# Order of the products in projections and in the ways out and down: by turns over two PSUM banks

## The chip, the cores and the metric

The kernel runs on one core of a Trainium2 chip. The metric is the device time of one execution in microseconds, the median of several runs; lower is better.

## The reference

Two networks run one after the other, in float32, on 256 tokens of width 1024. The first has two layers; each is a half-weighted SwiGLU feed-forward (inner width 2816), a mixing sublayer (retention with 4 heads beside forgetting attention with 8 heads, both gated and summed), and a second feed-forward. The second network takes the result and 256 context tokens: two layers of attention (windowed with sinks, then differential) and a mixture of 16 experts with two experts for each token.

```python
def swiglu(h, w_in, w_out):
    gu = h @ w_in
    a, b = gu[..., :D_FF], gu[..., D_FF:]
    return (jax.nn.silu(a) * b) @ w_out
...
rq, rk, rv, rg, fq, fk, fv, ff, gate_r, gate_f = split_cols(h @ w_in)
merged = sigmoid(gate_r) * y_ret + sigmoid(gate_f) * y_fox        # then @ w_out
...
for e in range(N_EXPERTS):
    y = (silu(h @ w_gate[e]) * (h @ w_up[e])) @ w_down[e]
    out = out + gates[:, e:e + 1] * y
```

Nearly all the work is products of a token matrix with a large weight matrix that is read once.

## The kernel before

**How a product is made.** Each float32 operand is split into a high part of type fp32r and the rest. For the weights, ScalarE writes HI from the landed tile RAW (L309), and VectorE writes LO = RAW - HI (L323, with a gain L325). The activations are transposed, and split likewise (L445 on ScalarE, L449 on VectorE, into FR). One k-slice of 128 then takes three products into the same sum: high by HI, high by LO, low by HI.

**Tiles and banks.** A token tile has 128 rows, its sum stands in one PSUM bank of 512 columns, and a bank is one of eight (PS0 to PS7). A stage hands them out in rotation (`Banks.take`). `freed[b]` lists the events that end the reading of a bank's last sum, and `pe_free` (L364) makes TensorE wait for them before the bank is opened again.

**Weight parts.** A weight chunk of 1 MB is cut into parts of 1024 columns' worth (SUB): two k-slices of 512 columns, four of 256, all eight of 8, or one k-slice of the full width 1024. HI and LO have five slots each; a slot is filled again when TensorE has used the part that was in it (`used m`).

**The three places.** `pe_gemm` (L368) multiplies one part after another for all token tiles. For a part it goes through the tiles, and for each tile through the part's k-slices (L381 to L383). `pe_proj` calls it for a whole projection: twice with four k-slices for 512 columns, once with eight for fewer. It is called for two tiles in the feed-forwards and the mixing sublayers (`ffn`, `mix`), for four in the attentions of the second network (`qa p0`, `qa p1`, `qb p3` to `qb p5`; two in `qb p1`), and for one in the experts (gate and up, 512 of the 1808 k-slice steps). `pe_ffn_out` (L585) is the way out of a feed-forward: two tiles by two halves of 512 columns, four banks. `pe_down` (L2140) is an expert's way down: one tile, two halves, two banks. `pe_by_tile` and `pe_ffn_end` do the same sums a whole tile at a time, and the change leaves them alone.

**Who reads the sums.** In a feed-forward ScalarE makes silu of a tile's first half (L651) and VectorE multiplies it with the second (L686). In `mix` VectorE rotates `rq` and `rk` (L1125 to L1129), ScalarE copies `rv`, `fq`, `fk`, `fv` (L1005), and VectorE gates and adds the branches (L1263 to L1267). In the attentions of the second network VectorE rotates tiles 0 and 1 of queries and keys (L1493, L1496), with GpSimd adding the two parts, and ScalarE copies tiles 2 and 3 (L1647, L2734) and all values (L1652, L2729). The reader of tile t waits for the event `name t`, which the last product of the tile raises.

**What sets the order.** Each engine's program is written out in full, in order; waits are on counting semaphores (class `Count`), and the same wait is issued once (`Waits`). Loads go out on SyncE's queue as RAW slots come free.

Of the kernel before, what the change touches and what calls it, by code (L numbers as in the profile page):

```python
# [125 lines left out]
def build(nc, A, out, consts, decay, known):  # L126

    with ExitStack() as ctx:
# [5 lines left out]
        def count(name):  # L134
            counts[name] = Count(ctx.enter_context(nc.semaphore(name)), None if known is None else known[name])
            return counts[name]
# [17 lines left out]
        PS = [ctx.enter_context(nc.psum_tensor(f"PS{i}", [P, 512], F32)) for i in range(8)]  # L154
# [5 lines left out]
        pe, act, dve, pool = (count(n) for n in ("pe_done", "act_done", "dve_done", "pool_done"))  # L160
# [56 lines left out]
        def tile(x, t):  # L217
            return x[:, :, t * P:(t + 1) * P]

        def half_of(t, v):  # L220
            return t[:, 512 * v:512 * v + 512]
# [8 lines left out]
        def plan(name, w, k0, nk, c0, ncol, gain, whole=False):  # L230
            n, ks, mine = len(chunks), max(1, SUB // ncol), []
            chunks.append((w, k0, nk, c0, ncol, gain))
            for k in range(0, nk, ks):
                mine.append(len(parts))
                if whole:
                    whole_parts.add(len(parts))
                else:
                    splits.append(len(parts))
                parts.append((n, k, min(ks, nk - k)))
            span.append((mine[0], mine[-1]))  # L240
            of.setdefault(name, []).extend(mine)
            return mine
# [18 lines left out]
        def halves_at(m):  # L261
            n, _, nk = parts[m]
            i = turn_of(m) % NSPLIT
            return (X[:, i, 0:nk * chunks[n][4]].rearrange("p (k c) -> p k c", k=nk) for X in (HI, LO))
# [99 lines left out]
        def pe_free(q, b):  # L364
            for c, event in freed[b]:
                q.wait_ge(*c.at(event))

        def pe_gemm(e, q, name, w, k0, nk, c0, ncol, xh, xl, tiles, banks, first, last, gain=None):  # L368
            for m in plan(name, w, k0, nk, c0, ncol, gain):
                _, k, kk = parts[m]  # L370
                hi, lo = halves_at(m)
                q.wait_ge(*lo_done.at(m))
                for i, t in enumerate(tiles):
                    b = banks[i]
                    if first and k == 0:
                        pe_free(q, b)
                    o = PS[b][:, 0:ncol]
                    for j in range(kk):
                        h, ll = tile(xh, t)[:, k + j, :], tile(xl, t)[:, k + j, :]
                        end = last and k + j == nk - 1  # L380
                        e.matmul(o, h, hi[:, j, :], start=first and k + j == 0, stop=False)  # L381
                        e.matmul(o, h, lo[:, j, :], start=False, stop=False)  # L382
                        x = e.matmul(o, ll, hi[:, j, :], start=False, stop=end)  # L383
                    if end:
                        x.then_inc(*pe.up(f"{name} {t}"))
                    elif i == len(tiles) - 1:
                        x.then_inc(*pe.up())
                pe.also(f"used {m}")

        def pe_proj(e, q, name, w, c0, ncol, xh, xl, tiles, banks, gain=None):  # L390
            if ncol > 256:
                pe_gemm(e, q, name, w, 0, 4, c0, ncol, xh[:, 0:4, :], xl[:, 0:4, :], tiles, banks, True, False, gain)
                pe_gemm(e, q, name, w, 4, 4, c0, ncol, xh[:, 4:8, :], xl[:, 4:8, :], tiles, banks, False, True, gain)
            else:
                pe_gemm(e, q, name, w, 0, 8, c0, ncol, xh, xl, tiles, banks, True, True, gain)
# [189 lines left out]
        def pe_ffn_out(e, q, s, w_out, j):  # L585
            c0, pc = BLOCKS[j]
            gh, gl = ffn_gt[j % 2]
            for t in range(2):
                q.wait_ge(*dve.at(f"{s} gT {j}{t} lo"))
            if j == 5:  # L590
                pe_ffn_end(e, q, s, w_out, c0, gh, gl)
                pc = 0
            for k0 in range(0, pc // P, 2):
                for m in plan(f"{s} out {j}", w_out, c0 // P + k0, 2, 0, D, None):
                    k = k0 + parts[m][1]
                    hi, lo = halves_at(m)
                    q.wait_ge(*lo_done.at(m))
                    first = j == 0 and k == 0
                    for t in range(2):
                        a, b = tile(gh, t)[:, k, :], tile(gl, t)[:, k, :]  # L600
                        for h in range(2):
                            if first:
                                pe_free(q, 4 + 2 * t + h)
                            o = PS[4 + 2 * t + h][:, :]
                            hh, ll = half_of(hi[:, 0, :], h), half_of(lo[:, 0, :], h)
                            e.matmul(o, a, hh, start=first, stop=False)  # L606
                            e.matmul(o, a, ll, start=False, stop=False)  # L607
                            x = e.matmul(o, b, hh, start=False, stop=False)  # L608
                    x.then_inc(*pe.up(f"used {m}"))
            pe.also(f"{s} out {j}")  # L610

        def pe_ffn_end(e, q, s, w_out, c0, gh, gl):

            mine = plan(f"{s} out 5", w_out, c0 // P, 2, 0, D, None)
            for t in range(2):
                for m in mine:
                    hi, lo = halves_at(m)
                    q.wait_ge(*lo_done.at(m))
                    a, b = tile(gh, t)[:, parts[m][1], :], tile(gl, t)[:, parts[m][1], :]
                    for h in range(2):  # L620
                        o, hh, ll = PS[4 + 2 * t + h][:, :], half_of(hi[:, 0, :], h), half_of(lo[:, 0, :], h)
                        e.matmul(o, a, hh, start=False, stop=False)
                        e.matmul(o, a, ll, start=False, stop=False)
                        x = e.matmul(o, b, hh, start=False, stop=m == mine[1])
                        if m == mine[1]:
                            x.then_inc(*pe.up(f"{s} y {t}{h}"))
                        elif t == 1 and h == 1:
                            x.then_inc(*pe.up())
                    if t == 1:
                        pe.also(f"used {m}")  # L630
# [1509 lines left out]
        def pe_down(e, q, name, w, xh, xl, banks):  # L2140
            for k0 in (0, 2):
                for m in plan(name, w, k0, 2, 0, D, None):
                    k = k0 + parts[m][1]
                    hi, lo = halves_at(m)
                    q.wait_ge(*lo_done.at(m))
                    for h in range(2):
                        if k == 0:
                            pe_free(q, banks[h])
                        o, hh, ll = PS[banks[h]][:, :], half_of(hi[:, 0, :], h), half_of(lo[:, 0, :], h)
                        e.matmul(o, xh[:, k, :], hh, start=k == 0, stop=False)  # L2150
                        e.matmul(o, xh[:, k, :], ll, start=False, stop=False)
                        x = e.matmul(o, xl[:, k, :], hh, start=False, stop=k == 3)  # L2152
                        if k == 3:
                            x.then_inc(*pe.up(f"{name}{h} 0"))
                        elif h == 1:
                            x.then_inc(*pe.up())
                    pe.also(f"used {m}")
# [827 lines left out]
```

## Time and profile before

| | |
|---|---|
| median of 3 runs | 2555.15 us (2549.94 to 2559.95) |
| profiled execution, first to last instruction | 2546.8 us |
| TensorE busy | 2319.3 us (91%), 11288 products |
| VectorE busy | 1628.4 us (64%) |
| ScalarE busy | 1325.1 us (52%) |
| DMA | mean 226 GB/s |
| mean granted TensorE clock | 0.961 |

The profiled execution's own time is known as its span; the runs' median is 8.35 us (0.3%) above it. In rows of the trace, start and length are in microseconds from the start of the span; "[1.27 <-DVE SC L1129]" says that the engine stood idle for 1.27 us and that the write of SC in line 1129 on VectorE ended the wait. PE is TensorE, DVE VectorE, ACT ScalarE. The lengths of products are modelled and overlap; the distance between their starts is what one costs.

### The profile page before, as it was taken

How to read it: one execution, taken by the hardware profiler on the slowest of the kernel's cores; microseconds unless marked ns; L12 is line 12 of the kernel's file. 1: busy time of each engine (PE TensorE's matmuls, PEld its weight loads, DVE VectorE, ACT ScalarE, POOL GpSimd, SP SyncE). 2: the span in 40 equal slices, each digit the busy share in tenths (PEclk: the TensorE clock that was granted, in tenths of full speed). 3: DMA queues.
4: the chain of work that ended last, by engine and by line, in shares of the span. 5: the costliest groups of instructions: out<-in, count | busy, mean ns of one | idle time of the engine just before them, and what ended most of it. 6: DMA issues, size and time to landing. Idle time of an engine off the chain costs nothing. (4 is left out here: it accounts for less than half of the span.)

```text
span 2546.8 us, 28830 instructions
## 1 busy us (share of the span) xinstructions
PE 2319.3 (91%) x11288; PEld 1860.0 (73%) x11288; DVE 1628.4 (64%) x2345; ACT 1325.1 (52%) x2009; POOL 153.9 (6%) x146
## 2 busy tenths in 40 slices
PE   8998989999999999999999997999958975999984
PEld 6887767888788777888776674787846854788862
DVE  5556355555655635655644677998886377889952
ACT  5555445555555535554424423777843251788840
POOL 0001000000000100000000000111022000011101
PEclk9999999999999989999999997999979997999997
DMA  7765475576576544568522447999973304899993
GB/s 264 259 211 191 153 279 176 188 248 235 197 248 239 184 173 147 174 231 301 211 83 88 146 183 295 351 377 369 365 277 99 101 1 149 316 364 362 351 339 120
DMA packets 177693, 575.79 MB, mean 226 GB/s; under 512 B 20101, under 2 KB 28741, under 8 KB 145808
## 3 DMA queue, kind: packets, MB, share of 16 engines
q1 hardware_dynamic: 152832, 502.97, 55.9%
q10 hardware_dynamic: 14064, 52.63, 5.2%
q0 software_dynamic: 10656, 18.29, 2.1%
q8 instruction: 91, 1.49, 0.2%
q14 instruction: 50, 0.41, 0.0%
HBM read 538.69 MB, written 55.67 MB: 233 GB/s over the span
## 5 line engine op out<-in xcount | busy, mean ns | idle before, releaser
L323 DVE TENSOR_TENSOR LO<-RAW,HI 128x1024 fp32r<-128x1024 f32 x558 | 660.6, 1223 | 201.4 <-ACT HI L309 200.0
L309 ACT ACTIVATE HI<-RAW 128x1024 fp32r<-128x1024 f32 x558 | 571.0, 1055 | 367.1 <-PE PS L383 192.1
L381 PE MATMUL PS<-HI,FR 128*128 128x512 f32 (+2 forms) x1808 | 697.0, 386 | 25.4 <-DVE FR L449 6.5
L383 PE MATMUL PS<-HI,FR 128*128 128x512 f32 (+2 forms) x1808 | 690.4, 382 | 0.0
L382 PE MATMUL PS<-LO,FR 128*128 128x512 f32 (+2 forms) x1808 | 689.5, 381 | 0.0
L309 ACT ACTIVATE HI<-RAW,SM 128x512 fp32r<-128x512 f32 (+2 forms) x576 | 361.0, 681 | 276.5 <-PE PS L383 157.1
L325 DVE SCALAR_TENSOR_TENSOR LO<-RAW,SM,HI 128x512 fp32r<-128x512 f32 (+2 forms) x576 | 379.1, 710 | 195.7 <-ACT HI L309 195.5
L381 PEld LDWEIGHTS PS<-HI,FR 128*128 128x128 f32 x1808 | 344.4, 190 | 95.8 <-issue 11.0
L383 PEld LDWEIGHTS PS<-HI,FR 128*128 128x128 f32 x1808 | 344.0, 190 | 65.9
L382 PEld LDWEIGHTS PS<-LO,FR 128*128 128x128 f32 x1808 | 344.3, 190 | 62.6
L449 DVE TENSOR_TENSOR FR<-PS,FR 128x512 fp32r<-128x512 f32 x224 | 144.3, 677 | 143.4 <-ACT FR L445 143.1
L445 ACT ACTIVATE FR<-PS 128x512 fp32r<-128x512 f32 x224 | 122.7, 587 | 206.1 <-PE PS L426 201.1
L426 PE MATMUL PS<-CN,SC 128*128 128x128 f32 x1056 | 156.6, 285 | 59.3 <-DVE SC L2762 25.2
L426 PEld LDWEIGHTS PS<-CN,SC 128*128 128x128 f32 x1056 | 133.1, 164 | 105.8 <-issue 38.4
L411 PE MATMUL PS<-HI,FR 128*128 128x512 f32 x336 | 138.2, 411 | 28.2 <-DVE FR L449 11.5
L412 PE MATMUL PS<-LO,FR 128*128 128x512 f32 x336 | 135.2, 402 | 0.0
L413 PE MATMUL PS<-HI,FR 128*128 128x512 f32 x336 | 135.0, 402 | 0.0
L608 PE MATMUL PS<-HI,FR 128*128 128x512 f32 x320 | 124.6, 389 | 0.0
L606 PE MATMUL PS<-HI,FR 128*128 128x512 f32 x320 | 124.5, 389 | 0.0
L607 PE MATMUL PS<-LO,FR 128*128 128x512 f32 x320 | 124.5, 389 | 0.0
L2150 PE MATMUL PS<-HI,FR 128*128 128x512 f32 x256 | 105.1, 410 | 10.2 <-DVE FR L449 6.0
L2152 PE MATMUL PS<-HI,FR 128*128 128x512 f32 x256 | 101.0, 395 | 0.0
(309 smaller groups left out, 2237.0 us busy)
## 6 DMA issues: line engine op xcount, KB each, us to landing
RAW<-in_w_ffn_in SPq DMA_DIRECT2D x88, 1024.0 KB, 5.2
RAW<-in_w_gate SPq DMA_DIRECT2D x68, 1024.0 KB, 7.5
RAW<-in_w_up SPq DMA_DIRECT2D x68, 1024.0 KB, 7.1
RAW<-in_w_down SPq DMA_DIRECT2D x64, 1024.0 KB, 7.2
RAW<-in_w_ada SPq DMA_DIRECT2D x48, 1024.0 KB, 5.0
RAW<-in_w_ffn_out SPq DMA_DIRECT2D x44, 1024.0 KB, 4.9
RAW<-in_w_in SPq DMA_DIRECT2D x44, 1024.0 KB, 5.0
YD<-CN ACTq DMA_DIRECT2D x32, 1024.0 KB, 5.5
```

What stands on the lines that cost most here:

```text
L309: e.activation(HI[:, i % NSPLIT, c], raw_of(j)[:, c], ACT.Copy, scale=1.0 if g is None else g).then_inc(*hi_done.up())
L323: e.tensor_tensor(LO[:, i % NSPLIT, c], raw_of(j)[:, c], hi, ALU.subtract).then_inc(*lo_done.up())
L325: e.scalar_tensor_tensor(LO[:, i % NSPLIT, c], raw_of(j)[:, c], g, hi, ALU.mult, ALU.subtract).then_inc(*lo_done.up())
L381: e.matmul(o, h, hi[:, j, :], start=first and k + j == 0, stop=False)
L382: e.matmul(o, h, lo[:, j, :], start=False, stop=False)
L383: x = e.matmul(o, ll, hi[:, j, :], start=False, stop=end)
L411: e.matmul(o, h, hi[:, j, :], start=r == 0, stop=False)
L412: e.matmul(o, h, lo[:, j, :], start=False, stop=False)
L413: x = e.matmul(o, ll, hi[:, j, :], start=False, stop=r == 7)
L426: x = e.matmul(PS[b][:, k * P:k * P + P], s, ident, start=True, stop=True, is_transpose=True)
L449: e.tensor_tensor(dst, turned(name, m), hi.bitcast(F32), ALU.subtract).then_inc(*dve.up(f"{name} lo"))
L608: x = e.matmul(o, b, hh, start=False, stop=False)
```

## The change

In `pe_gemm` the loop over the k-slices of a part is now outside and the loop over tiles inside: for a k-slice, high by HI for every tile, then high by LO for every tile, then low by HI for every tile. All tiles' banks are waited for ahead of the first product. In `pe_ffn_out` and `pe_down` the two halves take turns in the same way. The same products are issued, with the same operands, into the same banks. `pe_gemm` with one tile keeps its order.

```diff
@@ pe_gemm
-                for i, t in enumerate(tiles):
-                    b = banks[i]
-                    if first and k == 0:
-                        pe_free(q, b)
-                    o = PS[b][:, 0:ncol]
-                    for j in range(kk):
-                        h, ll = tile(xh, t)[:, k + j, :], tile(xl, t)[:, k + j, :]
-                        end = last and k + j == nk - 1
-                        e.matmul(o, h, hi[:, j, :], start=first and k + j == 0, stop=False)
-                        e.matmul(o, h, lo[:, j, :], start=False, stop=False)
-                        x = e.matmul(o, ll, hi[:, j, :], start=False, stop=end)
-                    if end:
-                        x.then_inc(*pe.up(f"{name} {t}"))
-                    elif i == len(tiles) - 1:
-                        x.then_inc(*pe.up())
+                if first and k == 0:
+                    for i in range(len(tiles)):
+                        pe_free(q, banks[i])
+                for j in range(kk):
+                    opens, end = first and k + j == 0, last and k + j == nk - 1
+                    for i, t in enumerate(tiles):
+                        e.matmul(PS[banks[i]][:, 0:ncol], tile(xh, t)[:, k + j, :], hi[:, j, :], start=opens, stop=False)
+                    for i, t in enumerate(tiles):
+                        e.matmul(PS[banks[i]][:, 0:ncol], tile(xh, t)[:, k + j, :], lo[:, j, :], start=False, stop=False)
+                    for i, t in enumerate(tiles):
+                        x = e.matmul(PS[banks[i]][:, 0:ncol], tile(xl, t)[:, k + j, :], hi[:, j, :], start=False, stop=end)
+                        if end:
+                            x.then_inc(*pe.up(f"{name} {t}"))
+                        elif i == len(tiles) - 1 and j == kk - 1:
+                            x.then_inc(*pe.up())
@@ pe_ffn_out (pe_down likewise)
-                            e.matmul(o, a, hh, start=first, stop=False)
-                            e.matmul(o, a, ll, start=False, stop=False)
-                            x = e.matmul(o, b, hh, start=False, stop=False)
+                            e.matmul(o[h], a, hh[h], start=first, stop=False)
+                        for h in range(2):
+                            e.matmul(o[h], a, ll[h], start=False, stop=False)
+                        for h in range(2):
+                            x = e.matmul(o[h], b, hh[h], start=False, stop=False)
```

## Rows read from the trace of the kernel before

**Rows 1.** The page, part 1: busy us, share, instructions.
```profile
PE 2319.3 (91%) x11288; PEld 1860.0 (73%) x11288; DVE 1628.4 (64%) x2345; ACT 1325.1 (52%) x2009; POOL 153.9 (6%) x146
```
**Rows 2.** The page, part 5: first products of a projection and of a way out.
```profile
L381 PE MATMUL PS<-HI,FR 128*128 128x512 f32 (+2 forms) x1808 | 697.0, 386 | 25.4 <-DVE FR L449 6.5
...
L606 PE MATMUL PS<-HI,FR 128*128 128x512 f32 x320 | 124.5, 389 | 0.0
```
**Rows 3.** Waits of TensorE: us in total, times, longest.
```profile
PE PS L381 <- ACT SC L1005: 5.6, 4, 1.4
PE PS L758 <- DMA RAW<-in_w_ada: 5.5, 6, 1.7
...
PE PS L381 <- DVE SC L1129: 3.2, 4, 1.3
```
**Rows 4.** Timeline of TensorE, a way out: start, length.
```profile
100.02 0.39 PE L607 MATMUL PS<-LO,FR 128*128 128x512 f32 x1
100.25 0.39 PE L608 MATMUL PS<-HI,FR 128*128 128x512 f32 x1
100.47 0.39 PE L606 MATMUL PS<-HI,FR 128*128 128x512 f32 x1
```
**Rows 5.** Timeline of TensorE, a projection where tile 1 follows tile 0.
```profile
108.63 0.39 PE L383 MATMUL PS<-HI,FR 128*128 128x512 f32 x1
108.86 0.39 PE L381 MATMUL PS<-HI,FR 128*128 128x512 f32 x1
```
**Rows 6.** Timeline of TensorE, `mix0 rv`: first products of tiles 0 and 1.
```profile
234.58 0.47 PE L381 MATMUL PS<-HI,FR 128*128 128x512 f32 x1 [0.34 <-DVE SC L1129]
...
237.46 0.50 PE L381 MATMUL PS<-HI,FR 128*128 128x512 f32 x1 [1.27 <-DVE SC L1129]
```
**Rows 7.** Timeline of ScalarE, ahead of `mix0 fv`.
```profile
248.72 1.27 ACT L1005 ACTIVATE SC<-PS,SM 128x512 f32<-128x512 f32 x2
```
**Rows 8.** Timeline of TensorE: `qa p0` tile 0, `qa p1` tile 1.
```profile
1300.09 0.47 PE L381 MATMUL PS<-HI,FR 128*128 128x512 f32 x1 [0.99 <-ACT SC L1652]
...
1325.66 0.50 PE L381 MATMUL PS<-HI,FR 128*128 128x512 f32 x1 [0.90 <-DVE SC L1496]
```
**Rows 9.** Timeline of ScalarE, last copy ahead of `qa p0` tile 3.
```profile
1302.36 0.41 ACT L1652 ACTIVATE SC<-PS 128x256 f32<-128x256 f32 x1
```
**Rows 10.** Timeline of TensorE: `qb p3` and `p4` tile 1, `p5` tile 0.
```profile
1972.32 0.50 PE L381 MATMUL PS<-HI,FR 128*128 128x512 f32 x1 [1.11 <-DVE SC L1496]
...
1996.42 0.50 PE L381 MATMUL PS<-HI,FR 128*128 128x512 f32 x1 [0.23 <-DVE SC L1496]
...
2020.30 0.47 PE L381 MATMUL PS<-HI,FR 128*128 128x512 f32 x1 [1.43 <-ACT XC L2729]
```
**Rows 11.** Timeline of ScalarE: copies ahead of `qb p5`; the last value copy.
```profile
2020.48 1.15 ACT L2729 ACTIVATE SC<-PS 128x512 f32<-128x512 f32 x2
...
2042.38 0.60 ACT L2729 ACTIVATE SC<-PS 128x512 f32<-128x512 f32 x1 [0.76 <-PE PS L383]
```
**Rows 12.** Timeline of VectorE, end of a feed-forward's first block.
```profile
37.72 0.75 DVE L686 SCALAR_TENSOR_TENSOR SC<-PS,SM,SC 128x512 f32<-128x512 f32 x1 [1.23 <-PE PS L383]
...
39.08 0.75 DVE L686 SCALAR_TENSOR_TENSOR SC<-PS,SM,SC 128x512 f32<-128x512 f32 x1 [0.61 <-PE PS L383]
```
**Rows 13.** Timeline of VectorE, the last sums of `mix0`.
```profile
428.75 0.69 DVE L1265 TENSOR_TENSOR SC<-SC,PS 128x512 f32<-128x512 f32 x1 [1.19 <-PE PS L383]
```
**Rows 14.** Waits of ScalarE: us in total, times, longest.
```profile
ACT HI L309 <- DMA RAW<-in_w_down: 46.4, 43, 4.1
```
**Rows 15.** Timeline of TensorE: products after a longer wait.
```profile
2107.41 0.59 PE L411 MATMUL PS<-HI,FR 128*128 128x512 f32 x1 [3.19 <-DVE LO L323]
2107.80 0.63 PE L412 MATMUL PS<-LO,FR 128*128 128x512 f32 x1
2108.23 0.63 PE L413 MATMUL PS<-HI,FR 128*128 128x512 f32 x1
```
**Rows 16.** Busy time by stretch; the number after POOL's is the granted clock.
```profile
2107.00:2111.00 4.00, 3.59 (x12) 2.90 (x13) 1.58 (x2) 1.06 (x1) 0.00 (x0) 0.58 0.77 316
```

More of the change, by code:

```diff
@@ L600, in pe_ffn_out @@
                         a, b = tile(gh, t)[:, k, :], tile(gl, t)[:, k, :]
+                        o = [PS[4 + 2 * t + h][:, :] for h in range(2)]
+                        hh, ll = ([half_of(z[:, 0, :], h) for h in range(2)] for z in (hi, lo))
                         for h in range(2):
@@ L603, in pe_ffn_out @@
                                 pe_free(q, 4 + 2 * t + h)
-                            o = PS[4 + 2 * t + h][:, :]
-                            hh, ll = half_of(hi[:, 0, :], h), half_of(lo[:, 0, :], h)
-                            e.matmul(o, a, hh, start=first, stop=False)
-                            e.matmul(o, a, ll, start=False, stop=False)
-                            x = e.matmul(o, b, hh, start=False, stop=False)
+                            e.matmul(o[h], a, hh[h], start=first, stop=False)
[3 more added lines that the diff above has]
+                            x = e.matmul(o[h], b, hh[h], start=False, stop=False)
                     x.then_inc(*pe.up(f"used {m}"))
@@ L2145, in pe_down @@
                     q.wait_ge(*lo_done.at(m))
+                    o = [PS[banks[h]][:, :] for h in range(2)]
+                    hh, ll = ([half_of(z[:, 0, :], h) for h in range(2)] for z in (hi, lo))
                     for h in range(2):
@@ L2148, in pe_down @@
                             pe_free(q, banks[h])
[L2149 to L2152, printed above, removed]
+                        e.matmul(o[h], xh[:, k, :], hh[h], start=k == 0, stop=False)
+                    for h in range(2):
+                        e.matmul(o[h], xh[:, k, :], ll[h], start=False, stop=False)
+                    for h in range(2):
+                        x = e.matmul(o[h], xl[:, k, :], hh[h], start=False, stop=k == 3)
                         if k == 3:
```

## The prediction

> **What bounds the kernel now.** Begin with the busy shares on the page: TensorE 91%, VectorE 64%, ScalarE 52% [rows 1]. A busy share doesn't prove a bound, so read the groups of instructions next, for how many products the change reaches [rows 2], then who TensorE waits for [rows 3], and last the timeline of TensorE around the changed loops [rows 4 to 6]. There the reader sees products start every 0.23 us with nothing between them, and idle time only where a bank is still being read or a split part is late. So up to the experts TensorE's own stream is the path, and a microsecond put into it there moves the end by nearly one. The stalls to look for are short: VectorE's rotation (L1129) holds a projection back four times for 3.2 us in all, ScalarE's copy (L1005) four times for 5.6 us [rows 3].
>
> **The change, part by part.**
>
> *The products themselves.* Of 1808 k-slice steps in `pe_gemm` [rows 2], 512 are the experts' gate and up with one tile (2 layers by 16 experts by 2 matrices by 8 slices), where the order stays. The rest is (1808 - 512) x 3 = 3888 products; the ways out have 320 x 3 = 960 and the ways down 2 x 16 x 4 x 2 x 3 = 768. That makes 5616 that now change bank at every step. Does a product gain when its neighbour writes another bank? The kernel before has both cases side by side. In a way out L607 to L608 stay in a bank, 100.02 to 100.25, 0.23 us; L608 to L606 goes to the next bank, 100.25 to 100.47, 0.22 us [rows 4]. In a projection the step from the last product of tile 0 to the first of tile 1 is 108.63 to 108.86, 0.23 us [rows 5]. Changing the bank is worth nothing to within the 0.01 us that the rows resolve. Below, a product is 0.227 us. The weight loads don't shrink either: PEld has 11288 entries for 11288 products [rows 1], so even two neighbours with the same activations load them twice now. Bounds for this term: if each of the 5616 were paid only its 512 columns at the 2.4 GHz level, 0.2133 us, the gain would be 5616 x 0.0134 = 75 us; the rows say zero, and I take zero.
>
> The Trainium skill, page "TensorE: Matmul & The Clock Gate", section "Back-to-back issue gap", gives about 216 ns for such a product when nothing else is in the way; the trace has 227. Were the difference a same-bank penalty, it would be (by that page, an estimate) 62 us to win, but the bank change in the trace shows no such step.
>
> *Banks waited for ahead of the group.* Before, TensorE ran tile 0's products while tile 1's bank was still being read. Now it stands until the last bank is free, and those products come after. The loss is the time of the products that used to run ahead of that moment. Feed-forward projections and `gr`, `gf`, `w_o` show no wait inside a group in the timeline and cost nothing here. The places where a bank is late:
> - `mix` `rv`, two layers: tile 1 started at 237.46 after 1.27 us of waiting, 2.88 us after tile 0 [rows 6]. Six products ran before; 6 x 0.227 = 1.36. The rotation of `rk`'s tile 0 also begins a little later, some 0.1. 2 x 1.45 = 2.9.
> - `mix` `fv` and `ff`, two layers: the wait is for ScalarE's copy, and two copies take 1.27 us [rows 7], so the second bank is 0.58 to 0.64 later. 4 x 0.58 = 2.3.
> - `qa p0`: four banks; the last copy ends at 1302.36 + 0.41 = 1302.77, tile 0 started at 1300.09 [rows 8, 9]. Of these 2.7 us some 0.35 were waiting anyway. 2.35.
> - `qa p1`, `qb p3`, `qb p4`: tile 1's bank is (nearly) the last one, with waits of 0.90, 1.11 and 0.23 us [rows 8, 10]. Six products each, 1.36; in `p1` and `p4` the rotation ahead of it also slips 0.2 to 0.3 (next part). 1.7 + 1.3 + 1.5 = 4.5.
> - `qb p5`: the fourth bank is free at 2020.48 + 1.15 = 2021.63, tile 0 started at 2020.30 [rows 10, 11]. 1.35.
> Together 2.9 + 2.3 + 2.35 + 4.5 + 1.35 = 13.4 us.
>
> *Early tiles end late.* With two tiles and two k-slices in the last part, tile 0 used to be ready six products before tile 1; now it is one before, so 5 x 0.227 = 1.13 us later; with four tiles tile 0 is 15 products later, 3.4 us. Tile 1's (the last tile's) end stays. So its readers do two or four tiles' work after the end that they did in part before it. Mostly that is hidden: in a feed-forward's later blocks the way out of the block before (48 products, 10.9 us) lies between. It is not hidden here:
> - First block of each feed-forward (no way out to run yet): VectorE's two products start at 37.72 and 39.08 with idle time before each, 0.75 us long [rows 12]. Now the first starts at 38.85, the second at 39.57 instead of 39.08, and the transposes behind them slip by 0.5 to 0.6. 4 x 0.55 = 2.2.
> - End of `mix`: VectorE's chain of four operations on the last sums begins at 428.75 right on tile 0's end [rows 13] and runs without a gap, so all of it slips 1.13; TensorE's transposes wait for it. 2 x 1.13 = 2.3.
> - End of `qb`'s projections: ScalarE copied each tile as it came, the last at 2042.38 to 2042.98 [rows 11]. Now all four come at once, the first 0.68 us ahead of that 2042.38; four copies at 0.56 to 0.58 end at 2043.9. 0.95.
> - The end of `qa`'s projections 0.15, the end of the experts' last way down 0.2 in each of two layers (half 0 is two products, 0.45 us, later). The other ways down I take as hidden: ScalarE has idle time for weights beside each, 46.4 us in 43 waits [rows 14]. If that cover were gone it would be up to 32 x 0.45 = 14 us.
> Together 2.2 + 2.3 + 0.95 + 0.55 = 6.0 us.
>
> *The clock.* New idle times add to old ones: 0.34 + 2.88 = 3.2 us at each `rv`, 0.99 + 2.7 = 3.7 at `qa p0`, about 3 at `qb p3`. After a wait of 3.19 us the granted clock falls to its lower level, 1.2 GHz, for a while (mean 0.58 in these 4 us) and a product costs 0.43 us, for six products, 6 x 0.2 = 1.2 us [rows 15, 16]. Bounds 0 and 4 x 1.2 = 5; I take two of four, 2.4, the middle.
>
> Sum: 0 + 13.4 + 6.0 + 2.4 = 21.8 us on the profiled 2546.8 us. About 0.6 of it I expect to vanish where TensorE waits for ada weights a little later in `mix`, up to 1.7 us at a time [rows 3]. That leaves 21.2. The profiled span is 8.35 us under the median of the runs, so I add it to the median: 2555.15 + 21.2 = 2576.3, say 2576, 0.8% slower.
>
> **The rivals.**
> *A same-bank turnaround is won back (faster).* Its place is every one of the 5616 products. It decides from 21.2 us / 5616 = 3.8 ns a product: above that the kernel is not slower. The full price, -75 + 21, gives 2501. For it speaks only that 0.227 is above 0.2133; against it stand rows 4 and 5. 0.06.
> *The stalls are paid back behind.* A later wait of TensorE (for ada weights, gathered rows, split parts) shrinks by as much as the stream came late, and the readers' lag is absorbed. Only the stalls that nothing follows, some 9 us (`qa p0`, `p1` and `qb p3` to `p5`), would stay: 2564, within what can be told from no change. For it: such waits exist [rows 3, 14]. Against it: the stage that follows starts from TensorE's own output nearly everywhere. 0.18.
> *The clock pays more.* If each stall over 2.5 us loses the higher level for several times as long as in rows 15, say 4 us at each of five places, the time is 2576 + 18 = 2594. The Trainium skill, same page, section "A second HAM failure mode: psum-queue depth-cycling", tells of a kernel that went through PSUM banks each iteration, idled briefly between groups and lost the clock; here a group's products still follow one another densely, and only the waits named above are new. 0.12.
> *Forecast as worked out*, 2566 to 2584: 0.64.
>
> **How the numbers follow.** About 0.5% (12.8 us) is what a measurement of this kernel can tell from no change. Faster: 0.06. Same: 0.18 for the paid-back case, and a piece of the forecast's own low end, taken from it as 0.02, 0.20. Slower: the rest, 0.74. The range reaches down to the paid-back case and up to the clock's: 2561 to 2592. The forecast's own range is 2566 to 2584.
>
> **What would show each step.** In the profile after: starts of products 0.227 us apart in ways out and projections, as before. TensorE's wait ahead of `rv` near 3.2 us in one piece instead of 0.34 and 1.27; ahead of `fv` and `ff` 2.0 instead of 1.41; ahead of `qa p0` 3.7. No waits between tiles of a group. VectorE's two products at the end of a first block back to back. A feed-forward as a whole longer by 0.55 us only. The prediction is wrong if products start closer than 0.224 us in the changed loops, if the total of idle time ahead of L381 does not rise by some 13 us, or if a stage with no late bank (blocks 1 to 5 of a feed-forward) changes its length.

## The result, and the profile after

The changed kernel takes 2591.22 us (median of 4 runs, 2583.9 to 2598.09) against 2553.38 (2549.94 to 2559.95): ratio 1.0142, interval [1.0118, 1.0167], which is 36.3 us more, between 30.1 and 42.6. The direction was forecast and the range holds the time, close to its upper end. The size was not: 21.2 us were forecast, and the time is nearest to the rival "the clock pays more" (2594).

The profiled execution after is the slowest of its four runs (2598.09), and the span of the one before (2546.8) lies 6.6 us under the median. The difference of the two spans, 49.3 us, is therefore too large; sizes below come from ratios or from single places.

The page after, busy us, share and instructions, as in [rows 1]:

```profile
PE 2346.4 (90%) x11288; PEld 1876.5 (72%) x11288; DVE 1624.0 (63%) x2345; ACT 1322.6 (51%) x2009; POOL 155.8 (6%) x146
```

Same products and same loads, yet TensorE is busy 27 us longer with them. So not only waiting was added: some products became slower.

They did not become slower by their order. TensorE's timeline in a way out after (start, length, line; x2 is two products) starts two in 0.45 to 0.46 us, 0.227 each, as in [rows 4]:

```profile
99.09 0.62 PE L606 MATMUL PS<-HI,FR 128*128 128x512 f32 x2
99.55 0.61 PE L608 MATMUL PS<-LO,FR 128*128 128x512 f32 x2
100.00 0.62 PE L610 MATMUL PS<-HI,FR 128*128 128x512 f32 x2
```

And 150 us of feed-forward, where no bank is late, hold the same 721 products and are alike to the second decimal of TensorE's busy time. Busy time by stretch; columns as in [rows 16]: length, PE, PEld, DVE, ACT, POOL, granted clock, DMA share, GB/s. Before:

```profile
50.00:200.00 150.00, 148.91 (x721) 125.44 (x720) 82.96 (x113) 76.73 (x113) 0.00 (x0) 1.00 0.69 238
```

After:

```profile
50.00:200.00 150.00, 148.91 (x721) 125.48 (x720) 81.83 (x112) 76.81 (x114) 0.00 (x0) 1.00 0.69 240
```

What changed is at the late banks. TensorE's waits for a bank after (us in total, times, longest), all six rows:

```profile
PE PS L379 <- ACT SC L1007: 7.9, 4, 2.0
...
PE PS L379 <- DVE SC L1131: 6.7, 2, 3.4
...
PE PS L379 <- DVE SC L1498: 6.0, 2, 3.1
...
PE PS L379 <- ACT SC L1654: 3.8, 1, 3.8
...
PE PS L379 <- ACT SC L2734: 2.9, 1, 2.9
...
PE PS L379 <- ACT SC L2739: 2.0, 1, 2.0
```

Before there were the two rows in [rows 3] (5.6 and 3.2) and these:

```profile
PE PS L381 <- DVE SC L1496: 2.5, 4, 1.1
...
PE PS L381 <- ACT XC L2729: 1.4, 1, 1.4
...
PE PS L381 <- ACT SC L1652: 1.0, 1, 1.0
```

13.7 us became 29.3: 15.6 more, where 13.4 were forecast. By place the added wait is 3.5 at `rv` (forecast 2.9), 2.3 at `fv` and `ff` (2.3), 2.8 at `qa p0` (2.35), 5.4 at `qa p1`, `qb p3` and `p4` (4.5), 1.5 at `qb p5` (1.35).

Behind such a wait TensorE's timeline after looks like this. At `rv` (238.26) two products take 0.99 and 0.85 us instead of 0.45, until the speed returns at 241.57; `qb p3` keeps its speed (four products in 0.99 us) though it waited 3.12 us; `p4` loses it (four in some 1.8 us) after 1.97:

```profile
238.26 1.19 PE L379 MATMUL PS<-HI,FR 128*128 128x512 f32 x2 [3.37 <-DVE SC L1131]
239.25 1.05 PE L381 MATMUL PS<-LO,FR 128*128 128x512 f32 x2
...
240.95 0.78 PE L379 MATMUL PS<-HI,FR 128*128 128x512 f32 x2
241.57 0.62 PE L381 MATMUL PS<-LO,FR 128*128 128x512 f32 x2
...
2000.66 1.15 PE L379 MATMUL PS<-HI,FR 128*128 128x512 f32 x4 [3.12 <-DVE SC L1498]
...
2026.39 1.98 PE L379 MATMUL PS<-HI,FR 128*128 128x512 f32 x4 [1.97 <-ACT SC L2739]
```

The first 3.40 us behind each of the eleven waits after show how often that happens (the waits, in order: 3.37, 1.99, 1.99, 3.38, 1.99, 1.99, 3.82, 2.84, 3.12, 1.97, 2.90 us). TensorE is busy all through each; only its clock differs:

```profile
238.26:241.66 3.40, 3.40 (x9) 2.71 (x10) 3.40 (x4) 0.00 (x0) 2.24 (x2) 0.55 0.17 22
253.67:257.07 3.40, 3.40 (x11) 2.70 (x12) 1.42 (x2) 1.08 (x2) 0.00 (x0) 0.69 0.52 198
301.97:305.37 3.40, 3.40 (x20) 3.40 (x20) 0.00 (x0) 0.00 (x0) 0.00 (x0) 0.61 0.00 0
873.67:877.07 3.40, 3.40 (x8) 2.72 (x9) 3.40 (x4) 0.00 (x0) 2.25 (x2) 0.50 0.18 26
890.47:893.87 3.40, 3.40 (x15) 2.81 (x16) 1.41 (x2) 1.44 (x3) 0.00 (x0) 1.00 0.49 190
937.13:940.53 3.40, 3.40 (x18) 3.40 (x19) 0.00 (x0) 0.00 (x0) 0.00 (x0) 0.57 0.02 5
1320.33:1323.73 3.40, 3.40 (x9) 2.75 (x10) 3.37 (x5) 0.79 (x1) 0.10 (x1) 0.56 0.00 0
1347.49:1350.89 3.40, 3.40 (x9) 2.69 (x10) 0.92 (x1) 0.24 (x2) 2.05 (x1) 0.54 0.40 99
2000.66:2004.06 3.40, 3.40 (x15) 2.85 (x16) 3.12 (x2) 0.00 (x0) 2.03 (x1) 1.00 0.36 77
2026.39:2029.79 3.40, 3.40 (x8) 2.72 (x9) 3.14 (x2) 0.74 (x1) 2.06 (x1) 0.51 0.23 72
2054.68:2058.08 3.40, 3.40 (x15) 2.85 (x16) 1.23 (x1) 0.79 (x1) 0.00 (x0) 1.00 0.00 0
```

Eight of eleven fell towards the 1.2 GHz level. At a granted clock c, 3.40 x (1 - c) us are lost, 11.8 in all. Before, fourteen waits of 0.23 to 1.43 us stood there, and behind twelve of them the clock was 1.00; the two others, at `ff`:

```profile
295.65:299.05 3.40, 3.40 (x29) 3.40 (x29) 0.48 (x3) 0.44 (x1) 0.00 (x0) 0.94 0.00 0
922.39:925.79 3.40, 3.40 (x20) 3.40 (x21) 0.00 (x0) 0.43 (x1) 0.00 (x0) 0.63 0.02 5
```

That is 1.5 us. The clock thus costs 10.3 us more than before at these places alone, where 2.4 were forecast.

The falls at `ff` need no wait. In e11 (below) TensorE goes into `ff` without one, and in both layers the clock falls there as well, in the midst of products of 8 columns, whose starts go from 0.11 to 0.21 us apart (second layer):

```profile
912.90 0.25 PE L382 MATMUL PS<-LO,FR 128*128 128x8 f32 x1
...
913.12 0.35 PE L381 MATMUL PS<-HI,FR 128*128 128x8 f32 x1
913.34 0.35 PE L382 MATMUL PS<-LO,FR 128*128 128x8 f32 x1
```

So six of the eight falls are new (9.0 us); at `ff` the clock falls before and after, and sooner after (1.3 us).

Of the 27 us that TensorE is busier in this pair of profiles, the late banks explain 10.3. The rest is not traced to a place. Part of it is likely a difference between executions: e1, e2 and e6 (below), which are not slower than the kernel before, have 2329.1, 2325.5 and 2327.3 us of busy time, against 2319.3 in the profile before.

Tiles that used to end early end late at the places that were forecast. After a feed-forward's first block VectorE's two products stand back to back (1.41 us in one row, [rows 12] had them apart), and TensorE starts the next projection at 40.94. At the end of `mix` VectorE's last chain starts on the last sums, 1.97 us idle, and TensorE waits 0.84 and 0.23 for it where it waited 0.19:

```profile
39.06 1.41 DVE L688 SCALAR_TENSOR_TENSOR SC<-PS,SM,SC 128x512 f32<-128x512 f32 x2 [2.37 <-PE PS L383]
...
437.36 0.69 DVE L1267 TENSOR_TENSOR SC<-SC,PS 128x512 f32<-128x512 f32 x1 [1.97 <-PE PS L383]
```

```profile
40.94 0.70 PE L379 MATMUL PS<-HI,FR 128*128 128x512 f32 x2
...
438.83 1.09 PE L426 MATMUL PS<-CN,HB 128*128 128x128 f32 x8 [0.84 <-DVE HB L1269]
```

Before, the same projection started 0.64 us sooner (forecast 0.55):

```profile
40.30 0.48 PE L381 MATMUL PS<-HI,FR 128*128 128x512 f32 x1
```

### The profile page after: what moved, and what is told of

Read it like the earlier page. It is cut to its first block and busy times, and to the rows that moved or that the text cites. A ratio compares the mean times of both kernels' runs of the same rounds, so it can differ in the third digit from the quotient of the medians.

```text
span 2596.1 us, 28838 instructions
## 1 busy us (share of the span) xinstructions
PE 2346.4 (90%) x11288; PEld 1876.5 (72%) x11288; DVE 1624.0 (63%) x2345; ACT 1322.6 (51%) x2009; POOL 155.8 (6%) x146
## 5 line engine op out<-in xcount | busy, mean ns | idle before, releaser
L379 PE MATMUL PS<-HI,FR 128*128 128x512 f32 (+2 forms) x1808 | 591.1, 389 | 40.7 <-ACT SC L1007 7.9
L381 PE MATMUL PS<-LO,FR 128*128 128x512 f32 (+2 forms) x1808 | 582.8, 384 | 0.0
L383 PE MATMUL PS<-HI,FR 128*128 128x512 f32 (+2 forms) x1808 | 581.7, 383 | 0.0
L379 PEld LDWEIGHTS PS<-HI,FR 128*128 128x128 f32 x1808 | 339.9, 193 | 109.0 <-issue 31.8
L381 PEld LDWEIGHTS PS<-LO,FR 128*128 128x128 f32 x1808 | 341.9, 193 | 65.3
L383 PEld LDWEIGHTS PS<-HI,FR 128*128 128x128 f32 x1808 | 340.1, 192 | 66.4
L411 PE MATMUL PS<-HI,FR 128*128 128x512 f32 x336 | 139.2, 414 | 27.9 <-DVE FR L449 11.5
L412 PE MATMUL PS<-LO,FR 128*128 128x512 f32 x336 | 135.9, 404 | 0.0
L413 PE MATMUL PS<-HI,FR 128*128 128x512 f32 x336 | 135.6, 404 | 0.0
L411 PEld LDWEIGHTS PS<-HI,FR 128*128 128x128 f32 x336 | 66.5, 198 | 47.2 <-DVE FR L449 14.7
L2153 PE MATMUL PS<-HI,FR 128*128 128x512 f32 x256 | 85.0, 414 | 15.5 <-DVE LO L323 8.8
L610 PE MATMUL PS<-HI,FR 128*128 128x512 f32 x320 | 98.6, 389 | 0.0
L606 PE MATMUL PS<-HI,FR 128*128 128x512 f32 x320 | 98.6, 389 | 0.0
L608 PE MATMUL PS<-LO,FR 128*128 128x512 f32 x320 | 98.5, 389 | 0.0
```

The lines of the kernel that those rows point to most:

```text
L379: e.matmul(PS[banks[i]][:, 0:ncol], tile(xh, t)[:, k + j, :], hi[:, j, :], start=opens, stop=False)
L381: e.matmul(PS[banks[i]][:, 0:ncol], tile(xh, t)[:, k + j, :], lo[:, j, :], start=False, stop=False)
L383: x = e.matmul(PS[banks[i]][:, 0:ncol], tile(xl, t)[:, k + j, :], hi[:, j, :], start=False, stop=end)
L411: e.matmul(o, h, hi[:, j, :], start=r == 0, stop=False)
L413: x = e.matmul(o, ll, hi[:, j, :], start=False, stop=r == 7)
```

## The experiments

Two theories. *Stalls*: the loss is made at the ends of a projection, of waits for the last bank, of what they do to the clock, and of tiles that end late; the order between costs nothing. *Order*: every product by turns costs a little, 36 us / 5616 = 6.5 ns, which single rows can't resolve. Kernels e1 to e4, e5 to e8 and e9 to e12 shared their runs of the kernel before. A difference in us is the ratio less one, times the median before.

**e1, e2, e3: one place each.** The new order in the ways out alone (e1), the ways down alone (e2), `pe_gemm` alone (e3); the two other functions are those of before.

> The kernel before with the turns only in pe_ffn_out (960 products). Theory of stalls (the loss comes from waits of TensorE and from the lower clock that follows them, the order itself is free): no wait and no reader of an early sum is touched here, so 0 us, ratio 1.000, and products in L606 to L610 0.227 us apart. Theory of order (each by-turn product costs a little more): 960 of 5616 products, a sixth of the 38 us, +6.5 us, ratio 1.0025.

> The kernel before with the turns only in pe_down (768 products). Stalls: ScalarE gets half 0 two products (0.45 us) later, 32 times; what it then splits for the next part is late by 0.1 to 0.2 us each time, TensorE waits for LO at the way down 9 us in all instead of 4; +1 to +6 us. Order: 768 of 5616, +5 us, and then without a longer wait for LO.

> The kernel before with the turns only in pe_gemm. Stalls: nearly all of the loss, +30 us (1.012), with TensorE's idle time ahead of L379 some 15 us above that ahead of L381 before. Order: 3888 of 5616 products, +26 us.

Measured: e1 0.9985 [0.9974, 0.9996], 3.8 us faster; e2 1.0006 [0.9993, 1.0019]; e3 1.0131 [1.0114, 1.0149], 33.5 us slower. The projections make the whole loss. The ways down are hidden, as the prediction took them. By the order theory the 960 products of the ways out should have cost 6.2 us, above e1's interval (1.0 to 6.6 us faster). That e1 is a little faster is explained by no row that was compared; it stays open.

**e4: the waits alone.** Old order, but all banks of a group are waited for ahead of it:

```diff
 if first and k == 0:
     for i in range(len(tiles)):
         pe_free(q, banks[i])
-for j in range(kk): ...            # by turns
+for i, t in enumerate(tiles): ...  # tile after tile, as before
```

> The kernel before, products in its old order, with only the waits for all tiles' banks moved ahead of the group. Stalls: the 13 us of waits ahead of the groups, and the lower clock that comes with them, some 7 us: +20 us (1.008). Order: no product has moved, 0 us.

Measured: 1.0103 [1.0085, 1.0121], 26.3 us. Here no product goes by turns, and yet most of the loss is there. TensorE's waits (six rows, 28.6 us together, the first two):

```profile
PE PS L382 <- ACT SC L1006: 7.9, 4, 2.0
...
PE PS L382 <- DVE SC L1130: 6.6, 2, 3.3
```

14.9 of the 26.3 us are idle time. The clock makes most of the rest. Behind the eleven waits of e4 it fell seven times (two of them at `ff`), which by 3.40 x (1 - c) costs 8.2 us more than before; two of the stretches (`rv` of both layers, each after 3.29 us of waiting):

```profile
236.02:239.42 3.40, 3.40 (x10) 2.67 (x11) 3.40 (x4) 0.00 (x0) 2.25 (x2) 0.63 0.20 23
869.98:873.38 3.40, 3.40 (x15) 2.81 (x16) 3.40 (x4) 0.36 (x1) 2.26 (x2) 1.00 0.17 25
```

14.9 + 8.2 = 23.1, inside e4's interval of 21.7 to 30.9.

**e5, e6: the ends put back.** In e5 the first part of a projection goes tile by tile again, each with its own bank wait; in e6 the last part too, and the ways down are those of before. What is between stays by turns.

```diff
+if (first and k == 0) or (last and k + kk == nk):   # e5: the first condition alone
+    ...                                              # the body of before
+else:
     for j in range(kk): ...                          # by turns
```

> The kernel after, but the first part of each projection goes tile by tile as before, each tile waiting for its own bank; all later parts, and the ways out and down, go by turns. Stalls: the waits ahead of the groups and their share of the clock are gone, about 20 of the 38 us: +18 us (1.007). Order: some 970 of 5616 products are back in the old order, +31 us.

> The kernel after, but the first and the last part of each projection go tile by tile as before, and the ways down are as before; the middle parts and the ways out stay by turns (about 2600 products). Stalls: neither a bank wait nor a reader is late, so 0 us (1.000, within 2 us). Order: 2600 of 5616, +17 us.

Measured: e5 1.0034 [1.0017, 1.0050], 8.7 us (4.3 to 12.8); e6 1.0006 [0.9992, 1.0021]. In e5 the bank waits are nearly those of before, and two of the five rows show it:

```profile
PE PS L382 <- ACT SC L1024: 5.6, 4, 1.4
...
PE PS L382 <- DVE SC L1148: 3.4, 4, 1.3
```

What e5 keeps is the tiles that end late; 6.0 us were forecast and lie in its interval. With both ends put back the loss is gone, though 3336 of the 5616 products still go by turns (792 steps of three in `pe_gemm`, 960 in the ways out). By the order theory they would cost 22 us; the interval of e6 ends at 5.4. That theory has fallen.

**e7, e8: more banks for `mix`.** Seven banks instead of four, in the kernel before (e7) and after (e8), so that no `mix` projection meets a bank that is still read:

```diff
-rot = Banks([0, 1, 2, 3])
+rot = Banks([0, 1, 2, 3, 4, 6, 7])
```

> The kernel before, with seven banks instead of four in the rotation of the mixing sublayers' projections. Stalls: TensorE no longer waits there for a bank (0.34 + 1.27 + 1.41 + 1.41 us in each of two layers, 8.9 us) and perhaps keeps the clock a little better: -9 to -14 us (0.995). Order: the waits are taken away here as well, so -9.

> The kernel after with the same seven banks. Stalls: the by-turns order costs nothing at rv, fv and ff, so besides the 9 us also the 5 us of the change there go, and the clock that went with them, 5 us: 38 - 19 = +19 us against the kernel before (1.0075). Order: only the 9 us of waits go, +29 us.

Measured: e7 0.9942 [0.9924, 0.9961], 14.8 us faster than before; e8 1.0050 [1.0033, 1.0067], 12.8 us slower than before. The change on seven banks costs 27.6 instead of 36 us: late banks of `mix` cost the kernel before time too, and the change more.

**e9, e10: the clock by itself.** e10 is the changed kernel again. e9 is the changed kernel with products into a free bank during the waits of `rv`, `fv`, `qa p0` and `qb p3` (12, 7, 13 and 10 of them); nothing reads those sums.

```diff
+def pe_keep(e, q, b, x, n):
+    pe_free(q, b)
+    for _ in range(n):
+        e.matmul(PS[b][:, :], tile(x, 0)[:, 0, :], x[:, 0:4, 0:P], start=True, stop=True)
```

> The kernel after with idle-filling products whose sums nobody reads (into a bank that is free): 12 ahead of rv, 7 ahead of fv (both in two layers), 13 ahead of qa p0 and 10 ahead of qb p3; they run while TensorE would wait for banks. If the lower clock after the new waits is a large part of the loss, those stretches keep the higher level and 1.2 to 1.6 us comes back at each of the six places, -7 to -10 us against the kernel after (1.011 against the kernel before). If the waits alone are the loss, it stays at 1.014 or is a little slower.

> The kernel after unchanged, as the neighbour that the filled one is compared with: 1.014, +36 us.

Measured: e9 1.0111 [1.0090, 1.0133], e10 1.0138 [1.0116, 1.0161]. The totals differ by 6.9 us (3.5 by the medians), and their intervals overlap. The places are plain. In e9 `rv` and `fv` (filled, the first two rows) keep the clock; `ff` and `qb p4` (not filled, the last two) lose it as in the changed kernel, `ff` as in e11 too:

```profile
238.44:241.84 3.40, 3.40 (x15) 2.84 (x16) 3.40 (x4) 0.39 (x1) 2.26 (x2) 1.00 0.19 24
252.44:255.84 3.40, 3.40 (x15) 2.84 (x16) 1.42 (x2) 1.47 (x3) 0.00 (x0) 1.00 0.51 195
299.08:302.48 3.40, 3.40 (x19) 3.40 (x19) 0.00 (x0) 0.00 (x0) 0.00 (x0) 0.59 0.00 0
...
2026.79:2030.19 3.40, 3.40 (x8) 2.72 (x9) 3.10 (x2) 0.70 (x1) 2.02 (x1) 0.50 0.42 79
```

TensorE's timeline in e9 shows the same at `qa p0` (four products in 0.93 us):

```profile
1318.26 1.09 PE L381 MATMUL PS<-LO,FR 128*128 128x512 f32 x4
1319.19 1.07 PE L383 MATMUL PS<-HI,FR 128*128 128x512 f32 x4
```

All six filled places ran at full clock. In the profile after four of these six had fallen (`rv` in both layers, `fv` in the first, `qa p0`), and in e10 the same four. Of the five places that were not filled four fell in e9 too, two of them `ff`. Over all places the loss by 3.40 x (1 - c) is 12.2 us in e10 and 5.2 in e9: 7.0 less, 5.7 of it at the filled places. At these places it is shown that the idle time takes the clock, and that work in its stead keeps it; that the whole time follows is likely, and not settled by the totals.

**e11, e12: hardly a late bank.** The seven banks of e7, and in both attention parts the second set of four banks for every other projection, in the old order (e11) and by turns (e12).

```diff
-rot = Banks([0, 1, 2, 3])                             # mix
+rot = Banks([0, 1, 2, 3, 4, 6, 7])
...
+four = {2: rot, 0: rot2, 1: rot}                      # qa; turns of tokens too
...
+four, back = (rot, rot, rot, high, low, high), (rot2, rot2, low, high)  # qb
-bb = [pe_bank(q, f"{s} p{blk} {t}", rot) for t in tiles]
+bb = [pe_bank(q, f"{s} p{blk} {t}", four[blk]) for t in tiles]
```

> The order of the kernel before, with seven banks in the mixing sublayers and, in the attentions of the second network, projections and turned tiles on the two halves of the eight banks by turns, so that no projection waits for a bank. Stalls: the -14.7 us of the mixing banks and another 7 to 10 us (idle 0.99, 0.27, 1.2, 0.23, 1.4, 0.5 and 1.43 us ahead of or inside the groups, and some clock): -22 us (0.991).

> The same banks with the order of the kernel after. Stalls: with no bank late, only the late early tiles (6 us) and what the ways down lose remain: 6 to 10 us slower than the same banks in the old order, -13 us against the kernel before (0.995). Order: the order's own cost stays whole, +15 us.

Measured: e11 0.9922 [0.9902, 0.9942], 2537.53 us; e12 0.9967 [0.9953, 0.9981], 2546.47 us. e11 beats both kernels. In its timeline `rv` (the `L381` row) follows the turned tiles with no wait:

```profile
233.20 1.04 PE L426 MATMUL PS<-CN,SC 128*128 128x128 f32 x8
233.99 0.47 PE L381 MATMUL PS<-HI,FR 128*128 128x512 f32 x1
```

With nearly all late banks gone the change costs 2546.47 - 2537.53 = 8.9 us by the medians, 11.5 by the ratios, and not 36. e12 still waits for a bank four times, 3.4 us, which e11 doesn't:

```profile
PE PS L379 <- ACT SC L2722: 2.7, 3, 0.9
...
PE PS L379 <- ACT SC L1631: 0.7, 1, 0.7
```

The other 5.5 to 8.1 us are near the 6.0 forecast for tiles that end late; the intervals of both runs are too wide to tell more.

## Why the prediction was right in direction and short in size

*The products themselves* (0 us): right. The starts stay 0.227 us apart, the stretch from 50 to 200 us is unchanged, and e6 loses nothing that can be told with 3336 products by turns. (The upper bound of 75 us counts all 5616 products as 512 columns wide; 480 of them are 256 or 8 wide, which takes some 6 us off it.)

*Banks waited for ahead* (13.4): right, 15.6 after and 14.9 in e4. Each place is within 0.9 us of its forecast.

*Early tiles end late* (6.0): right within what was measured, 8.7 (4.3 to 12.8) in e5 and 5.5 to 8.1 by e11 and e12. The ways down are hidden, as taken (e2).

*The clock* (2.4): this step failed. It was mis-sized: 10.3 us at the late banks after, 8.2 in e4. The price of one place was near, 1.0 to 1.7 us against 1.2. The count was not. The prediction looked for waits near the 3.19 us of [rows 15] and took two of the four such places. Three of the four fell, 4.7 us. Three more places, at which it expected no fall, fell behind waits under 3 us: `fv` in the first layer, `qa p1` and `qb p4` (1.99, 2.84 and 1.97 us), 4.3 us. The last 1.3 are the earlier falls at `ff`. The bound of 5 us was wrong for the same reason: it allowed for falls at four places only, because the one fall in its rows stood behind a long wait.

The sum is then 15.6 + 10.3 + 5.5 to 8.7 = 31 to 35 us, within the measured 30.1 to 42.6. The 0.6 us that was to vanish in waits for ada weights isn't seen: those waits are 5.5 us before [rows 3], 6.6 after, and between 3.8 and 7.9 in the other runs.

*The rivals.* A same-bank turnaround wins nothing that shows: the starts are as far apart as before, and e6 is not faster. The stalls were not paid back: the loss is larger than the 15.6 us of them. (The stalls that this rival left standing, "some 9 us", add up to 2.35 + 4.5 + 1.35 = 8.2.) The clock did pay more, by another way than that rival said: not 4 us at each of five places but some 1.5 at six. The Trainium skill, page "TensorE: Matmul & The Clock Gate", section "A second HAM failure mode: psum-queue depth-cycling", tells of short idle times between groups that cost the clock. This trace agrees as to the idle time (e9); going through the banks with hardly any idle time between held the clock at 1.00 from 50 to 200 us.

## What to carry to other kernels

Before products are interleaved over several banks, list for each group when each of its banks comes free and who reads the first finished tile: the interleaved group starts with the last bank and gives its first tile late. Price a new wait of TensorE as its length plus the slow products behind it, here another two thirds of the wait. Spreading the projections over more banks, so that none is late, was worth more here than either order of the products (e11, 0.8% faster).

## What the runs showed of the hardware that was not expected

The clock fell after waits far shorter than the one in [rows 15], 1.97 and 1.99 us, and did not always fall after 3.1: `qb p3` ran at 1.00 in the profile after (3.12 us of waiting) and at 0.71 in e3 (3.10). The same wait in the same kernel can go either way: behind 2.90 us at `qb p5` the clock was 1.00 in one execution of the changed kernel and 0.50 in another (e10). At `ff` it fell with no wait ahead of it (e11), while TensorE was busy with products of 8 columns. The length of the wait alone doesn't decide it; what else does stays open.
